# Moving seven modulation products and one tap product to later places in TensorE's order of an S5 scan stage

**Profiler page.** The page is one execution under the profiler, slowest core; times in us unless marked ns, Lnnn a source line. Parts: engine busy times, 40 slices in busy tenths (PEclk is TensorE's granted clock), DMA queues, the critical chain, the costliest instruction groups (busy, mean ns, idle before and its releaser), DMA issues. The chain is left out here.

```text
span 3017.9 us, 41599 instructions
## 1 busy us (share of the span) xinstructions
PE 2896.4 (96%) x15038; PEld 2311.7 (77%) x15038; DVE 2029.8 (67%) x2339; ACT 1585.8 (53%) x1722; POOL 531.7 (18%) x469
## 2 busy tenths in 40 slices
PE   8999999997999999899999889999999999999999
PEld 4677888764787888676677778888888888888887
DVE  8542234568632235746663489999999999999998
ACT  5242223234632323435542267777777777777775
POOL 1002100012112100003100022232232222222221
PEclk9999999997999999999999999999999999999999
DMA  8322222221023222011013399999999999999995
GB/s 343 135 98 98 112 84 84 88 72 43 15 112 112 98 99 104 29 36 63 1 42 112 125 357 396 387 387 386 382 384 379 385 388 387 387 385 383 382 380 223
DMA packets 88780, 638.39 MB, mean 212 GB/s; under 512 B 10432, under 2 KB 11648, under 8 KB 25952
## 3 DMA queue, kind: packets, MB, share of 16 engines
q1 hardware_dynamic: 78448, 599.44, 50.9%
q0 software_dynamic: 9936, 36.75, 4.5%
q10 hardware_dynamic: 288, 0.69, 0.1%
HBM read 610.79 MB, written 26.05 MB: 211 GB/s over the span
## 5 line engine op out<-in xcount | busy, mean ns | idle before, releaser
L3050 DVE TENSOR_TENSOR arena_rounded<-arena,arena_rounded 128x2048 fp32r<-128x2048 f32 x420 | 951.4, 2287 | 92.3 <-ACT arena_rounded L3046 92.3
L3046 ACT ACTIVATE arena_rounded<-arena 128x2048 fp32r<-128x2048 f32 x420 | 801.5, 1918 | 210.5 <-PE banks L264 134.9
L262 PE MATMUL banks<-arena_rounded,operand_rounded 128*128 128x512 f32 (+1 forms) x2064 | 819.3, 397 | 6.7 <-remote 2.4
L263 PE MATMUL banks<-arena_rounded,operand_rounded 128*128 128x512 f32 (+1 forms) x2064 | 803.4, 389 | 0.0
L264 PE MATMUL banks<-arena_rounded,operand_rounded 128*128 128x512 f32 (+1 forms) x1504 | 584.6, 389 | 0.0
L262 PEld LDWEIGHTS banks<-arena_rounded,operand_rounded 128*128 128x128 f32 x2064 | 389.3, 189 | 87.0 <-issue 6.5
L263 PEld LDWEIGHTS banks<-arena_rounded,operand_rounded 128*128 128x128 f32 x2064 | 389.6, 189 | 76.9 <-issue 1.0
L264 PEld LDWEIGHTS banks<-arena_rounded,operand_rounded 128*128 128x128 f32 x1504 | 283.9, 189 | 59.1
L262 PE MATMUL banks<-operand_rounded,arena_rounded 128*128 128x512 f32 (+2 forms) x712 | 267.2, 375 | 6.0 <-PE banks L264 5.2
L263 PE MATMUL banks<-arena_rounded,arena_rounded 128*128 128x512 f32 (+1 forms) x688 | 266.6, 387 | 0.0
L264 PE MATMUL banks<-operand_rounded,arena_rounded 128*128 128x512 f32 (+2 forms) x712 | 263.7, 370 | 0.0
(11 more groups left out here) (498 smaller groups left out, 3873.2 us busy)
## 6 DMA issues: line engine op xcount, KB each, us to landing
arena<-in_gate SPq DMA_DIRECT2D x140, 1024.0 KB, 8.2
arena<-in_up SPq DMA_DIRECT2D x140, 1024.0 KB, 8.2
arena<-in_down SPq DMA_DIRECT2D x140, 1024.0 KB, 6.4
arena<-in_dense SPq DMA_DIRECT2D x62, 2048.0 KB, 7.9
arena<-in_dense SPq DMA_DIRECT2D x6, 1024.0 KB, 5.5
small<-in_rows SPq DMA_DIRECT2D x7, 512.0 KB, 7.7
resid<-in_x SPq DMA_DIRECT2D x4, 512.0 KB, 6.7
expert_sums<-operand SPq DMA_DIRECT2D x4, 512.0 KB, 3.7
```

The costliest lines, as they stand in the source:

```text
L262: nc.tensor.matmul(out, left[0], right[0], start=start, stop=False)
L263: nc.tensor.matmul(out, left[0], right[1], start=False, stop=False)
L3046: nc.scalar.activation(high[q % NHI], raw[:, q, :], ACT.Copy).then_inc(high_ready, 1)
L3050: nc.vector.tensor_tensor(low[q], raw[:, q, :], high[q % NHI].bitcast(F32), ALU.subtract).then_inc(low_ready, 1)
```

**Timings so far.**

| what | value |
|---|---|
| time, median of 3 runs | 3019.75 us (3018.87 to 3021.67) |
| profiled execution, its own time | 3019.75 us |
| its span in the profile | 3017.9 us |
| PE busy, of the span | 2896.4 us (96%) |
| DVE busy | 2029.8 us (67%) |
| ACT busy | 1585.8 us (53%) |
| mean granted clock of TensorE | 0.986 |
| moved by DMA | 638.39 MB, mean 212 GB/s |

**Task.**

```python
u = (h @ w_in).reshape(bsz, seq, SSM_GROUPS, SSM_CH)
...
bu_re = jnp.einsum('bsgc,gpc->bsgp', u, bbar_re)
bu_im = jnp.einsum('bsgc,gpc->bsgp', u, bbar_im)
...
_, _, xs_re, xs_im = lax.associative_scan(combine, (a_re, a_im, bu_re, bu_im), axis=1)
y = (jnp.einsum('bsgp,gcp->bsgc', xs_re, c_re)
     - jnp.einsum('bsgp,gcp->bsgc', xs_im, c_im)
     + d_skip[None, None] * u)
...
"w_ada": nrm(ks[4], (L, D_MODEL, N_MOD * D_MODEL), 0.5 * D_MODEL ** -0.5)
```

**Modification.** TensorE's order in this stage is changed. `ada(6)` moves from before `tapped(0)` to after `turn(3)`, `ada(7)` to after the first two gathers, `ada(8)` to after the last two, and `ada(9)`, `ada(10)` and `ada(11)` to a place behind `from_states(1)`. `tapped(3)` moves from after the last two gathers to before them. The functions and the other engines' programs are unchanged.

```diff
             turn(0)
             ada(5)
             turn(1)
-            ada(6)
             tapped(0)
             turn(2)
-            ada(7)
             tapped(1)
             turn(3)
-            ada(8)
-            ada(9)
+            ada(6)
             pe.wait_ge(g_kept_act, 8)
             pe.wait_ge(g_kept_dve, 8)
             gather(0)
             gather(1)
-            ada(10)
+            ada(7)
+            tapped(3)
             pe.wait_ge(run_read, 4)
             gather(2)
             gather(3)
-            tapped(3)
-            ada(11)
+            ada(8)
             from_states(0)
             from_states(1)
+            ada(9)
+            ada(10)
+            ada(11)
             pe.wait_ge(ada_copied, 1)
             tapped(2)
             pe.wait_ge(run_read, 8)
```

**Outcome.** The kernel now needs 0.67% more time.

The changed kernel took 3039.79 us (median of four; 3039.28 to 3040.28; one more execution on record took 3043.06), against 3019.61 before: 20.2 us more, a ratio of 1.0067 (95% interval 1.0052 to 1.0084). The profiled execution took 3039.52 us, its span is 3037.7 us, the mean granted clock 0.984.

What follows compares the result with a forecast made beforehand. TensorE and the turning of the weight ring were the limits. The stage would end at 141.6 us against 133.2, plus 1 to 2 for the clock: 8.4 to 10.4 us lost, passed on serially, giving 3029.3 us, range 3025 to 3034.

Steps and rivals of the forecast that it cites:

- The main cause: Late modulation products 9, 10, 11 follow each other; product 11's chunk queues behind product 9's 2 MB: wait of 8.9 us.
- the sum: Durations and waits added through the changed stage, ending with the last states at 141.6 us against 133.2 before.
- the clock: Behind the wait for product 11's chunk: a clock that falls there adds 1 to 2 us.
- the prediction's own first step: Ahead of the gathers: three products leave, VectorE's copy still ends at 85.4 us, gathers start 0.9 us sooner.
- the pauses of 2.71 and 1.69 us: TensorE's pauses ahead of the late products, given as 2.7 and 1.7 us, may be covered: the second gain.

Runs made afterwards that it cites:

- the filling of 11: Changed kernel with 11 dummy products between product 6 and the first gather: ratio 1.0054; with the new chunk order as well: 3026.64 us, ratio 1.0012.

**Why the prediction was wrong, though its cause was right.**

The forecast was 3029.3 us (3025 to 3034), a loss of about 10 us; the kernel took 3039.8, a loss of 20.2. The loss arose in the stage of the change, from the first transpose of `turn(0)` to the first product of the next stage, which took 97.7 us in place of 76.5 and began 0.9 us sooner. Product n stands for `ada(n)`, tap n for `tapped(n)`, the states for `from_states`. Step by step:

**The main cause was forecast, and a little too small.** The changed order puts modulation products 9, 10 and 11 behind each other. Products 10 and 11 share one slot of the weight ring, so the chunk of product 11 can be asked for only when product 10 is done, and it stands behind the 2 MB that product 9 released. I forecast waits of 1.0 us ahead of product 10 and 8.9 ahead of product 11; measured were 0 and 11.14. Part of the difference is that the sum let the chunk be there when the transfers end, and product 11 began 1.1 us after that (139.44 against about 138.3). When the chunks were only put into another order, so that the one of product 11 was asked for after product 8, the wait was gone and the distance to the kernel before fell from 20.2 to 6.6 us (ratio 1.0022, interval 1.0004 to 1.0040), with TensorE's order unchanged. When the three products alone were moved, in the kernel before, the wait was 11.19 us and the loss 21.1 us. So this is what makes the kernel slower: the wait of 11 us, and the slower products that come with it. The Trainium skill, "DMA: Bandwidth & Descriptors", section "Queues, rings and completion order", says that on each DMA engine the descriptors of an issuing engine's row are consumed in ring order; the trace agrees, with 4.19 MB in one block of 10.9 us and product 11, whose chunk was asked for second, released only at its end.

**The step that failed most is the clock.** I allowed 1 to 2 us for it, only behind the wait for the chunk. That part held: product 11 took 3.36 us in place of 1.9. But measured by the waits and the rest of the stage, the same products took 6.5 us longer (76.3 against 69.8), and 4.8 us of that lie in the first two gathers, far ahead of the wait: the products that I had counted as merely moved away from there had kept TensorE busy until VectorE's last copy of turned grams was done. Without them it paused 2.48 us, and the gathers ran at a granted clock of 0.50 for 14.81 us (14.51 of work) instead of 10.99 (9.67). With the pause filled by products of no use they took 7.75 us at 1.00. The pause followed from the prediction's own first step, in which three products leave and the copy still ends when it did; I gave it no price. The sum also took product 10 and tap 2 at full speed, without saying so, though in the kernel before they ran slow (product 10 3.58 us, tap 2 5.20 us for 15 of its 16 records): against the durations in the sum, the products took about 8.5 us longer.

**The pauses did not vanish.** The sum left out the pauses of 2.71 and 1.69 us that the profile gives to "issue" (TensorE waits for nothing that it shows), as if new waits would cover them. All pauses of this kind together went from 5.7 us to 4.5: a gain of 1.2, not of 4.4. The longest, 3.25 us, now stood inside the states of tiles 0 and 1.

**What held:** the gathers start only 0.8 us sooner, counted from the start of the stage (28.4 us against 29.2), because VectorE's copy sets them; 0.9 was forecast. The copy of the modulation bank now stands bare with 0.73 us, forecast 0.9. The later second scan of VectorE, which ends at 124.5 instead of 118.8 us, costs nothing: the last states begin at 148.5.

**The range** was drawn round the sum, 5 us either way, with a clock term that was a guess. (The 8.4 to 10.4 us given for the sum are 8.4 without that term and 9.4 to 10.4 with it.) The waits for weights came out 1.2 us over the forecast, the pauses 3.2 over (4.5 us, where the sum holds only the 1.3 inside the first gathers), and the speed of the products about 7 over: together 11 us, which is what the forecast missed of the stage. With the two causes removed, the chunks in another order and the pause filled with 2.4 us of dummy products, the kernel is 2.4 us above the one before (ratio 1.0008, 0.9999 to 1.0018), not told from zero. Its stage is 2.7 us longer, and the waits account for that: 1.7 us more for VectorE ahead of the transposes, 0.7 for the copy of the modulation bank, 0.4 more in pauses.

**What to carry to other kernels.**

A product that reads a ring slot has two jobs: its own work, and the request that it lets go. Before products are moved together, write down for each pair on one slot the time between the end of the first and the start of the second, and set it against the transfer and whatever stands ahead of it in the queue; here another order of the chunks alone took about 13.6 of the 20.2 us off. And a product that seems to stand in the way may be filling a wait: price what TensorE does in the pause that it leaves, also at half the clock.

**What the runs showed of the hardware.**

- The gathers (products of 32 rows by 64 columns) could run at the low clock for long. After a pause of 2.48 us they ran at a granted clock of 0.50 in the changed kernel (14.81 us) and of 0.56 with the new order of the chunks (12.59 us), and the second pair in the kernel with the three products moved alone, whose clock was at 0.50 already 2.4 us before a pause of 2.73, ran at 0.50 for 13.86 us. TensorE was busy for 98 to 100% of these stretches by the profile. The clock was at 1.00 again within product 7 or tap 3, whichever followed. With the pause of 2.48 us filled, the gathers ran at 1.00 (7.75 us). 0.50 is 1.2 GHz of 2.4. The Trainium skill, "TensorE: Matmul & The Clock Gate", section "What's actually happening", says that throttled is the default and that activity releases it; the low clock behind the pause of 2.48 us agrees, but these gathers, busy for 14.51 of 14.81 us, did not bring the clock back, and there the measurement decides.
- A pause does not always bring the clock down. A wait of 2.33 us ahead of transposes was followed by transposes at their full speed with the new order of the chunks (12 in 1.53 us), and by slow ones with the filling of 11 as well (12 in 2.18 us).
- Pauses that the profile gives to "issue" end 2.2 to 3.5 us after the start of a 16 KB packet of the queue that the DMA view calls "instruction" (21 of 21 in the stages of the eight traces, 0.30 to 3.73 us long). At the last states they were 3.46 to 3.73 us long in the three kernels in which weights were landing as they began, and 0.99 to 1.69 us in the five others. The Trainium skill, "Runtime: NRT & Kernel Launch", section "Instruction fetch mechanics", says that a sequencer fetches its instructions by a DMA queue of its own and that the cost is mostly hidden; the packets agree with the first, but pauses of up to 3.73 us are not hidden, and there the measurement decides.
